# A hybrid decoder layer on eight cores: the order of the first transfers, the place of the sums of squares, and the banks and halo table at the start of the attention

**Trace summary.** The page is one execution under the profiler, slowest core; times in us unless marked ns, Lnnn a source line. Parts: engine busy times, 40 slices in busy tenths (PEclk is TensorE's granted clock), DMA queues, the critical chain, the costliest instruction groups (busy, mean ns, idle before and its releaser), DMA issues.

```text
span 1209.9 us, 21435 instructions; the slowest of 8 cores (1196.4 to 1209.9 us)
## 1 busy us (share of the span) xinstructions
PE 1078.2 (89%) x7744; PEld 619.5 (51%) x7744; DVE 690.7 (57%) x1146; ACT 559.1 (46%) x843; POOL 227.8 (19%) x217
## 2 busy tenths in 40 slices
PE   0887999999788869899999799999999969799996
PEld 0443566668556645455555455444444425455553
DVE  1443533444698877664565677777777757222223
ACT  1432334333788873526554455555555545121111
POOL 1332222110033300000000033333333324100000
PEclk9998999999898889899999899999999979899998
DMA  9598643226200079302000012211112222801113
GB/s 173 131 196 200 154 84 75 39 43 178 106 3 2 8 142 214 127 1 53 1 1 1 1 35 33 33 33 31 34 35 35 35 35 49 144 1 57 56 57 111
DMA packets 52454, 83.10 MB, mean 69 GB/s; under 512 B 2176, under 2 KB 44288, under 8 KB 51968
## 3 DMA queue, kind: packets, MB, share of 16 engines
q0 software_dynamic: 22288, 35.68, 18.5%
q1 hardware_dynamic: 30064, 46.06, 12.4%
HBM read 104.82 MB, written 12.58 MB: 97 GB/s over the span
## 4 chain that ended last, share of the span: by engine, by line
PE 58%; ACT 13%; DVE 9%; issue 9%; DMA 7%; POOL 5%; ACTq 0%; DVEq 0%; POOLq 0%; SPq 0%
PE psall L424 40%; PE psall L701 12%; POOL act L1297 4%; PE psall L545 3%; DMA w_in<-w_in 3%; ACT tv L943 3%; ACT tg L943 3%; DVE tv L1187 3%; PE psall L506 3%; ACT e_sb L817 2%; DVE tg L1183 2%; ACT tg L932 2%; DMA xs<-xT 1%; DMA wdn<-w_down 1%; DVE hN L972 1%
## 5 line engine op out<-in xcount | busy, mean ns | idle before, releaser
L424 PE MATMUL psall<-hf,wup 128*128 128x412 bf16 (+1 forms) x1760 | 324.5, 339 | 20.6 <-DMA wup<-w_up 11.8
L424 PEld LDWEIGHTS psall<-hf,wup 128*128 128x128 bf16 x1760 | 166.3, 97 | 178.8 <-issue 55.5
L1297 POOL TENSOR_TENSOR act<-tg,tv 128x410 bf16<-128x410 f32 (+1 forms) x110 | 116.0, 1054 | 360.7 <-ACT tg L932 360.7
L424 PE MATMUL psall<-hN,w_in 128*128 128x384 bf16 (+3 forms) x1152 | 170.9, 309 | 2.9 <-DMA w_in<-w_in 2.9
L701 PE MATMUL psall<-act,wdn 128*128 128x410 bf16 (+1 forms) x880 | 162.9, 340 | 8.1 <-DMA wdn<-w_down 5.6
L943 ACT ACTIVATE tg<-psall,vecs 128x410 f32<-128x410 f32 (+1 forms) x110 | 76.2, 693 | 157.6 <-POOL act L1297 143.4
L424 PEld LDWEIGHTS psall<-hN,w_in 128*128 128x128 bf16 x1152 | 113.0, 98 | 58.0 <-issue 3.6
L701 PEld LDWEIGHTS psall<-act,wdn 128*128 128x128 bf16 x880 | 86.4, 98 | 78.6 <-issue 12.4
L1183 DVE SCALAR_TENSOR_TENSOR tg<-psall,vecs,tg 128x410 f32<-128x410 f32 (+1 forms) x110 | 70.8, 644 | 83.3 <-ACT tg L943 83.3
L817 ACT ACTIVATE e_sb<-psall 128x1024 bf16<-128x1024 f32 x96 | 94.7, 1022 | 14.6 <-PE psall L506 13.3
L972 DVE SCALAR_TENSOR_TENSOR hN<-xs,vecs,rstd 128x384 bf16<-128x384 f32 (+2 forms) x72 | 51.3, 777 | 82.0 <-ACT rstd L717 82.0
(11 more groups left out here) (122 smaller groups left out, 1320.9 us busy)
## 6 DMA issues: line engine op xcount, KB each, us to landing
wup<-w_up POOLq DMA_DIRECT2D x22, 512.0 KB, 5.2
xs<-xT SPq DMA_DIRECT2D x7, 1536.0 KB, 11.9
yT<-xres SPq DMA_DIRECT2D x16, 410.0 KB, 3.3
w_in<-w_in POOLq DMA_DIRECT2D x6, 1024.0 KB, 16.0
wdn<-w_down POOLq DMA_DIRECT2D x8, 704.0 KB, 10.6
xres<-xT SPq DMA_DIRECT2D x3, 1640.0 KB, 46.4
xs<-xT SPq DMA_DIRECT2D x4, 1024.0 KB, 10.6
V<-vscr SPq DMA_DIRECT2D x2, 2048.0 KB, 12.3
```

What stands on the lines that cost most here:

```text
L424: m = t.matmul(out, lhsT=lhsT, rhs=rhs, start=i == 0, stop=i == len(pairs) - 1)
L1297: g.tensor_tensor(out=act_of(j, q)[:, 0:n], in0=tg[i % 2][:, 0:n], in1=tv[i % 2][:, 0:n], op=ALU.mult).then_inc(s_ab, 1)
```

**Timings so far.**

| what | before |
|---|---|
| time, median of 3 runs | 1208.67 us (1205.93 to 1209.57) |
| profiled execution, own time | 1211.41 us |
| its span, slowest of 8 cores | 1209.9 us (1196.4 to 1209.9) |
| TensorE matmul busy | 1078.2 us (89%) |
| VectorE busy | 690.7 us (57%) |
| ScalarE busy | 559.1 us (46%) |
| GpSimd busy | 227.8 us (19%) |

**Task.**

```python
# x (4, 4096, 1024); one layer
h = rms_norm(x, g_mix)
q, k, v, gate_b, gate_c, x_in = split(h @ w_in, 6)        # 512 columns each
# 8 heads x 64: three causal patterns (window, dilation) = (128,1), (512,4), (2048,16),
# bias by distance on the logits, merged by their softmax denominators
attn = merge(dilated_window_attention(q / 8, k, v, rel_bias, w, d) for (w, d) in patterns)
conv = gate_b * causal_dwconv3(gate_c * x_in)
x = x + concat(rms_norm(attn), rms_norm(conv)) @ w_out
x = x + cross_attention(rms_norm(x), rms_norm(mem))        # 4 heads, 256 memory tokens
x = x + (silu(gate) * val) @ w_down                        # gate, val = causal_dwconv3(rms_norm(x) @ w_up) + b
return rms_norm(x, g_final)
```

**Change tried.** The first transfers no longer leave together: the second and third token block wait until the first has landed, the key weights until the value weights have, and the query weights, which were issued after the third block's scaling, until the key weights have; the B, C and X weights move up by one block each. In the context blocks the sum of squares, the reciprocal root and the scaling of the next block stand behind two value groups in place of all (three in the blocks of 384 tokens). The score banks are four that the last B, C and X groups don't touch, and the output banks are the rest. The exponential of the halo table moves from ahead of the first batch to ahead of batch 8; its transfer is issued where it was. A few SBUF addresses move by 64 bytes.

```diff
-            return [("sq", j + 1)] + vs + [("st", j + 1), ("ln", j + 1), ("h", j + 1)] + ks
+            return [("sq", j + 1)] + vs[0:2] + [("st", j + 1), ("ln", j + 1), ("h", j + 1)] + vs[2:] + ks
...
+    S_BANK = [b for b in range(8) if b // 2 not in {bank_no[NB - 1, what, 3] // 2 for what in "BCX"}][0:4]
+    O_BANK = [b for b in range(8) if b not in S_BANK]
...
-                take(2 * (n % 2) + h)
+                take(S_BANK[2 * (n % 2) + h])
...
-            b0 = 4 + 2 * (bt["grp"] % 2)
+            b0 = O_BANK[2 * (bt["grp"] % 2)]
...
-        act.wait_ge(d_xtab, 16)
-        a.activation(out=xtab, in_=xtab, func=AF.Exp).then_inc(s_T, 1)
...
-                b0 = 2 * (n % 2)
+                b0 = S_BANK[2 * (n % 2)]
+                if n == 8:
+                    act.wait_ge(d_xtab, 16)
+                    a.activation(out=xtab, in_=xtab, func=AF.Exp).then_inc(s_T, 1)
...
         load_w(G_V)
+        pool.wait_ge(d_win[G_V], 16)
         load_w(G_K)
         h_of(0)
+        pool.wait_ge(d_win[G_K], 16)
+        load_w(G_Q)
         for j in range(NB):
             for what, k in orders[j]:
                 if what == "h":
                     h_of(k)
-                    if k in (2, 3, 4, 5):
-                        load_w((G_Q, G_B, G_C, G_X)[k - 2])
+                    if k in (2, 3, 4):
+                        load_w((G_B, G_C, G_X)[k - 2])
...
         load_x(0)
         sy.dma_start(out=vecs, in_=vecs_d[:, :]).then_inc(d_vecs, 16)
+        sp.wait_ge(d_x[0], 16)
         load_x(1)
         load_x(2)
```

More of the change, by code:

```diff
@@ L103, in build_program @@
     hN = [sb(f"hN{i}", (160000, 167424)[i], 8 * MAXN, BF16) for i in range(2)]
[L104 to L110, removed]
+    vst = [sb(f"vst{i}", off, 512, BF16) for i, off in enumerate((166336, 173760, 174784, 199360, 200384, 201408, 202432, 203456))]
+    c_sb = sb("c_sb", 175872, MAXN)
+    ub = v3(sb("ub", 177472, 4 * 400), 4)
+    t1 = sb("t1", 183872, MAXN)
+    rstd1 = sb("rstd1", 185472, MAXN)
+    wm3 = [v3(sb(f"wm{i}", 187072 + 4096 * i, 8 * 256, BF16), 8) for i in range(2)]
+    memn = sb("memn", 195264, 8 * 256, BF16)
     memn3 = v3(memn, 8)
@@ L505, in qk @@
                         rows = slice(64 * h, 64 * h + 64)
-                        m = t.matmul(bank(2 * (n % 2) + h, u["n"], 256 * ui + u["col"]),
+                        m = t.matmul(bank(S_BANK[2 * (n % 2) + h], u["n"], 256 * ui + u["col"]),
                                      lhsT=kT3[rows, bt["hp"], cols(k0, u["d"], 128)],
@@ L510, in qk @@
             for h in range(2):
-                free[2 * (n % 2) + h] = (s_e, n + 1)
+                free[S_BANK[2 * (n % 2) + h]] = (s_e, n + 1)
         def out_cols(bt, o, u):
@@ L1036, in gather @@
             dve.wait_ge(s_av, batches.index(bt) + 1)
-            b0 = 4 + 2 * (gr % 2)
+            b0 = O_BANK[2 * (gr % 2)]
             src = v3(psall[:, b0 * 512:b0 * 512 + 1024], 2)
```

**Predicted.** It took the first 105 us (transfers, normalisation) and the 8 us before the attention's first exponential as the bounds. 6 + 5 + 4.5 = 15.5 us off 1208.7 gave 1193 us, range 1186 to 1200.

**Outcome.** Change in run time: -0.84%.

| what | before | after |
|---|---|---|
| median, 6 runs each | 1210.68 us (1205.93 to 1214.46) | 1199.93 us (1198.22 to 1203.93) |
| profiled execution, own time | 1211.41 us | 1198.22 us |
| its span, slowest of 8 cores | 1209.9 us | 1196.7 us |

The ratio is 0.9916, with a 95% interval of 0.9886 to 0.9945: about 10.2 us less (0.0084 of 1210.68). The direction was as predicted; the gain was two thirds of the 15.5 us, and the time lies at the upper edge of the range of 1186 to 1200 us.

A forecast was written before the change was run, and what follows sets the result against it.

The forecast's parts named there:

- The attention's start: Between last projection group and first exponential: table moved and free score banks let the first weighting start 4.5 us earlier.
- the row of the transfers: First 105 us: value weights, key weights and token blocks sent one after another bring the keys 6 us earlier.
- the early sums: Projection: sums of squares one value group earlier hide waits of 5.6 us for the normalised block; 5 us go.
- 16.8 us: TensorE's wait for squares, taken as that for the first own block in the projection; claimed to stay at 16.8 us.
- The row by need: First 105 us: first transfers ordered by need, 6.5 MB instead of 8 before the keys' end; 6 us earlier.

The follow-up runs named there:

- the six variations: Six follow-up kernels, each the changed kernel with one part put back or its transfers or waits reordered; measured between 1199.8 and 1205.31 us.

**Why the prediction was right in direction and half again too large.**

**Main cause of the outcome.** The kernel became 10.2 us faster, and as much is there at the first weighting of the attention (307.4 us before, 297.2 after, mean of the eight cores). 4.6 us are the wait for the halo table's landing, taken off the start of the attention; 5.6 us are an earlier end of the projection (298.7 to 293.1 us). Of these, 2.9 us are there when the second block's value groups start (42.8 and 39.9 us): the value weights landed earlier. Another 2.6 us come between there and the sums of the first own block, where the earlier sums of squares took away 5.4 us of waits for the normalised block and half of that is lost again. Behind them little changed: in the kernels before and after and in the six variations, the projection ended 201 to 202 us after ScalarE started on the first own block (200.8 at the least, 202.2 at the most), so what is saved up to there does reach the end, as the prediction said.

**The attention's start: predicted 4.5, measured 4.6 us.** The sum was right but for a small misreading (the first weighting before stands at 313.40 in the trace, not at 313.2): it moved to the end of the last convolution. Two causes were given, the halo table and the score banks that the convolution held. With the table's exponential alone put back, and the new score banks kept, the first weighting came 8.8 us after the first scores again (8.7 before, 4.1 after), so the banks alone gave nothing: the 3.9 us of waiting for a bank lay in the shadow of the table's 6.62 us transfer. Whether they add something once the table is out of the way is not shown; the table alone was not moved.

**The projection: predicted 11 us, measured 5.6.** The prediction took 6 us for the row of the transfers (value weights, key weights and token blocks one after the other) and 5 us for the early sums (the sums of squares of the next block one value group earlier, so that TensorE doesn't wait for the normalised block). Both terms came out smaller.

The first failed step was to add them as if each reached the end by itself, on the ground that what is saved in the stage reaches the end whole. With the early sums but the old transfers the projection ended at 298.2 us, 0.5 us before the old kernel; with the new transfers and late sums at 295.8 us, 2.9 us before it; with both at 293.1 us, 5.6 us before it. The early sums are worth 0.5 us alone, hardly more than two executions of the same projection differ (0.4), and 2.7 us on top of the transfers. They do take away the waits for the normalised block. Where the gain went shows in TensorE's time from the second block's first value group to the sums of the first own block (rounded):

| us, mean of 8 cores | before | new transfers, late sums | old transfers, early sums | both (changed kernel) |
|---|---|---|---|---|
| waits for the normalised block | 5.4 | 5.4 | 0 | 0 |
| waits for the tokens of the first own block | 1.5 | 0.1 | 5.9 | 1.4 |
| waits for the tokens of an earlier block | 0 | 0 | 1.2 | 1.3 |
| the same matmuls | 50.3 | 51.3 | 50.5 | 51.7 |
| other gaps | 0.1 | 0.1 | 0.3 | 0.3 |
| whole | 57.2 | 56.9 | 57.9 | 54.6 |

With the old transfers the first own block, issued earlier, took 18.0 us to land in the mean (13.3 before the change), and the gain came back as waits for tokens. In the changed kernel half of it is kept. 1.3 us went to a block that came late on two cores, and 1.4 us to the matmuls, which took longer where the granted clock had fallen (last section).

A misread row went with it. The longest wait of TensorE for ScalarE's squares, 16.8 us, was taken for the wait for the first own block and said to stay. The timeline of the kernel before (core 1: start, us, instruction, then the wait before it) shows which is which:

```profile
16.84 1.87 PE L424 MATMUL psall<-hN,ones 128*128 128x256 bf16 x8 [16.84 <-ACT hN L726]
...
105.37 2.80 PE L424 MATMUL psall<-hN,ones 128*128 128x396 bf16 x8 [5.85 <-ACT hN L726]
```

The 16.8 us are the start of the program, before anything has landed. The first own block cost 5.85 us on this core, the slowest, and 1.5 us in the mean. That it stays was right of the mean (1.4 us in the changed kernel), but it is no fixed cost: between 0 and 5.9 us in the variations, it is where the engines' gains went.

**The row by need: right in direction, too large.** The second failed step was to carry the 6 us by which the keys were to come earlier on to the end. The keys' groups started 5.0 us earlier in the mean, but the second block only 2.9 us. In both kernels its value groups start 14.8 us after those of the first block (the sums of squares, the root and the scaling lie between), and those moved by 2.9 us (28.0 to 25.1), although the value weights landed 7.7 us earlier (27.9 to 20.2). In between stands GpSimd's scaling of the first block, which now comes behind its wait for these weights; the prediction named it, but gave it no time in its sum. With GpSimd's scaling put ahead of its waits the first value groups did start at 22.1 us, but then the key weights came 2 us later, beside a token block that left earlier, and the projection ended at 293.2 us, as it did with the waits (293.1).

The estimate of 6 us also had the first three token blocks leave together. The third waits for the first block's scaling in both kernels; it was issued at 21.9 us before and 25.0 after.

One more thing was given no time in the sum: the other weight groups, moved one block up, fill a stretch where the DMA engines were half idle (share 0.53 from 42 to 54 us before, 0.87 after, mean of the cores). With the row alone and the groups left in their old places the projection ended at 295.5 us; the groups' places gave the other 2.4 us.

**The transfers share the engines.** The first own block's 1584 KB landed 7.8 us after its issue when hardly any weights were in flight beside it, 13.1 us in the changed kernel, beside the last weight group and, for the last 3 us, the memory tokens, and 18.0 us with the old transfers and the early sums, beside two weight groups in turn and, for the last 8 us, the memory tokens (means of the eight cores). The Trainium skill, page "DMA: Bandwidth & Descriptors", section "Issuing engines are not separate DMA queues", says that transfers issued by different engines run on the same 16 DMA engines and interleave; by that rule, the weights on GpSimd's queue and the tokens on SyncE's queue take time from each other, and the trace agrees with the three numbers above.

**What stays open.** Holding the last weight group back until that block had landed made the block land 5.3 us sooner and the kernel no faster (1199.8 us): on three cores the fifth context block was late. Why it is late on some cores and not on others (in the changed kernel 18.5 us on core 1 and 12.4 us on core 0, for the same 1536 KB) was not tried. The two cores of the changed kernel where it was late, 1 and 7, moved fewer bytes altogether from 54 to 84 us, 183 and 185 GB/s against 203 to 231 on the others.

**What to carry to other kernels.**

Before adding two savings of one stage, look for the next thing that neither of them moves; here, with the old transfers, what the early sums saved came back as a wait for a token block, and they were worth 0.5 us without the new transfers and 2.7 us with them. A wait put on an engine to order its transfers also holds back that engine's own work: the value weights came 7.7 us earlier and the first value groups only 2.9 us. A small transfer whose landing is waited for at a change of stage can cost most of its latency: with the table of 80 columns waited for (6.15 us on the slowest core), three engines stood still there for 4.0 to 6.6 us, and when it was waited for eight batches later, ScalarE did not wait for it on any core. In a list of waits, find the longest one in the timeline before giving it a name.

**What the runs showed of the hardware that was not expected.**

Behind the wait ahead of the second block the granted clock fell, but not on every core. The first 16 value matmuls of 128x512 of the second block, with the wait before them, on cores 5 and 1 of the changed kernel:

```profile
42.46 5.30 PE L427 MATMUL psall<-w_in,hN 128*128 128x512 bf16 x16 [2.62 <-POOL hN L1240]
...
41.49 3.61 PE L427 MATMUL psall<-w_in,hN 128*128 128x512 bf16 x16 [3.03 <-DVE hN L975]
```

Windows of core 5, with the granted clock third from the end:

```profile
42.46:44.00 1.54, 1.54 (x5) 0.65 (x6) 0.00 (x0) 0.78 (x1) 0.59 (x1) 0.63 1.16 148
44.00:46.00 2.00, 2.00 (x6) 0.72 (x5) 0.00 (x0) 0.24 (x1) 1.87 (x2) 0.50 1.21 167
46.00:48.00 2.00, 2.00 (x11) 0.89 (x10) 0.00 (x0) 0.50 (x2) 0.00 (x0) 0.93 1.01 216
48.00:50.00 2.00, 2.00 (x13) 1.02 (x12) 0.00 (x0) 1.09 (x3) 0.00 (x0) 1.00 1.07 387
```

The 0.50 is the lower level, 1.2 GHz. Before the fall TensorE had worked for 3.65 us at 1.00 and then stood still for 2.62 us. Core 1 had done the same work, stood still for 3.03 us and stayed at 1.00, so the length of the wait alone does not decide; what does was not tried. Over the eight cores these 16 matmuls took 5.1 us in the mean (over 4.9 us on six cores, 3.61 us on cores 1 and 7), and 3.6 us on every core of the kernel before, which waited here for 1.9 us at the most. These 1.5 us stand behind the second block's start, so they are no part of what the keys lost there; they are part of what the early sums lost. The Trainium skill, page "TensorE: Matmul & The Clock Gate", section "What's actually happening", says that the throttled state is the default and that activity releases it; the trace of core 5 agrees, with 0.50 behind the wait and 1.00 after some microseconds of matmuls.
